# Two narrower unit widths in the expert phase, with matmuls split into column halves

### Which function is being tuned?

```python
def _clamped_swiglu(gu):
    g = jnp.minimum(gu[..., ::2], SWIGLU_LIMIT)
    lin = jnp.clip(gu[..., 1::2], -SWIGLU_LIMIT, SWIGLU_LIMIT)
    return g * jax.nn.sigmoid(SWIGLU_ALPHA * g) * (lin + 1.0)
...
    logits = (hf @ w_router).astype(jnp.float32) + b_router.astype(jnp.float32)
    top_val, top_idx = lax.top_k(logits, TOP_K)
    gates = jax.nn.softmax(top_val, axis=-1)
...
    def expert_block(args):
        tok, e = args
        xb = hf[tok]
        act = _clamped_swiglu(xb @ w_gate_up[e] + b_gate_up[e])
        return act @ w_down[e] + b_down[e]
...
    out = jnp.zeros((n_tok, D), jnp.float32).at[sorted_tok].add(sorted_gate[:, None] * y_sorted)
```

### Which lines change?

Widths 96 and 112 are added ahead of 128. In units of these widths each matmul with 128 weight columns becomes two with 64, the second writing to PSUM partitions 64 to 127; the accumulation over `k` alternates between the two. Units of 128 and more are as before. The tables of widths get a second `iota`, and the waits on their semaphore count one more.

```diff
-WIDTHS = tuple(range(P, UNIT + 1, 8))
+NARROW = (96, 112)
+WIDTHS = NARROW + tuple(range(P, UNIT + 1, 8))
+HALF = P // 2
...
+            def columns(n):
+
+                return ((0, P),) if n >= P else ((0, HALF), (HALF, HALF))
+
             def gate_up(n, u1, w1):
...
                         for k in range(KD):
-                            last = nc.tensor.matmul(gup[:, j % 4, half * UNIT:half * UNIT + n],
-                                                    w[i][:, k, c + half:c + 2 * P:2], xT[:, k, 0:n],
-                                                    start=(k == 0), stop=(k == KD - 1))
+                            for at, m_ in columns(n):
+                                last = nc.tensor.matmul(gup[at:at + m_, j % 4, half * UNIT:half * UNIT + n],
+                                                        w[i][:, k, c + 2 * at + half:c + 2 * (at + m_):2], xT[:, k, 0:n],
+                                                        start=(k == 0), stop=(k == KD - 1))
...
-                        last = nc.tensor.matmul(gup[:, i % 4, 0:n], w[s_][:, k, c:c + P], aT[:, k, 0:n],
-                                                start=(k == 0), stop=(k == FS - 1))
+                        for at, m_ in columns(n):
+                            last = nc.tensor.matmul(gup[at:at + m_, i % 4, 0:n], w[s_][:, k, c + at:c + at + m_], aT[:, k, 0:n],
+                                                    start=(k == 0), stop=(k == FS - 1))
...
-                if n == P:
+                if n <= P:
                     for q in (2, 3):
                         pe.wait_ge(xT_c[q], u1)
...
-                if n == P:
-                    with pe.If(width_of(pe, u1) == 0):
+                if n <= P:
+                    with pe.If(width_of(pe, u1) < WIDTHS.index(P) + 1):
                         turn_x(2, u1, 1)
                         turn_x(3, u1, 1)
```

More of the change, by code:

```diff
@@ L1287, in _ @@
             nc.gpsimd.iota(ef[:], [[1, E]], base=0, channel_multiplier=0, allow_small_or_imprecise_dtypes=True).then_inc(consts, 1)
-            nc.gpsimd.iota(widths[:], [[WIDTHS[1] - WIDTHS[0], len(WIDTHS) - 1]], base=WIDTHS[0], channel_multiplier=0,
+            k = len(NARROW)
+            nc.gpsimd.iota(widths[:, 0:k], [[NARROW[1] - NARROW[0], k]], base=NARROW[0], channel_multiplier=0,
+                           allow_small_or_imprecise_dtypes=True).then_inc(consts, 1)
+            nc.gpsimd.iota(widths[:, k:], [[8, len(WIDTHS) - 1 - k]], base=P, channel_multiplier=0,
                            allow_small_or_imprecise_dtypes=True).then_inc(consts, 1)
@@ L1475, in _ @@
                 pe.wait_ge(xT_c[q], 1)
-            pe.wait_ge(consts, 7)
+            pe.wait_ge(consts, 8)
             pe.wait_ge(bias_v, 1)
@@ L1521, in _ @@
             dve.wait_ge(cnt_mm, 1)
-            dve.wait_ge(consts, 6)
+            dve.wait_ge(consts, 7)
             nc.vector.tensor_copy(cnt[:], yp[:, 0, 0:E])
```

### Where does the old version spend its time?

How to read it: one execution, slowest core, us unless ns; L and a number is a source line. 1 busy time by engine, 2 the same in 40 slices (tenths; PEclk the granted TensorE clock), 3 DMA queues, 4 the chain that set the end, 5 groups by cost and what they waited for, 6 DMA issues and landing times.

```text
span 2699.8 us, 45085 instructions
## 1 busy us (share of the span) xinstructions
PE 2523.5 (93%) x17439; PEld 2235.4 (83%) x17440; DVE 930.7 (34%) x2550; ACT 589.4 (22%) x1425; POOL 266.9 (10%) x327
## 2 busy tenths in 40 slices
PE   7999996999999559999999999999999999999975
PEld 4777773566665359999999999999999999999975
DVE  1232323344443233434434343433333332232221
ACT  2121212333332202122221212222122111111101
POOL 0000001011000111101111111101101100011000
PEclk9999997999999779999999999999999999999987
DMA  8400005010000079989888888888887876666520
GB/s 294 61 9 14 0 1 215 14 55 32 32 31 31 39 259 318 299 284 294 295 286 298 292 287 295 292 287 278 283 271 261 270 255 225 225 225 223 190 63 16
DMA packets 239879, 499.50 MB, mean 185 GB/s; under 512 B 16768, under 2 KB 19352, under 8 KB 239792
## 3 DMA queue, kind: packets, MB, share of 16 engines
q1 hardware_dynamic: 223568, 452.90, 47.2%
q0 software_dynamic: 16224, 45.34, 8.4%
HBM read 460.58 MB, written 33.42 MB: 183 GB/s over the span
## 4 chain that ended last, share of the span: by engine, by line
PE 62%; issue 2%; DMA 1%; DVE 0%; POOLq 0%; POOL 0%; DVEq 0%; ACT 0%; SPq 0%; ACTq 0%
PE c_gu L1414 39%; PE c_gu L1433 19%; PE c_y L1393 2%; PE c_tr L1386 2%; DMA idx<-slots 0%; DMA xg<-h_rows,idx 0%; DMA rawd<-in_b_down 0%; POOL out L1310 0%; PE c_tr L1379 0%; POOLq L1234 0%; DVE xT L1588 0%; PE c_y L1375 0%; DVE y L1596 0%; POOLq L1242 0%; PE c_y L1367 0%
## 5 line engine op out<-in xcount | busy, mean ns | idle before, releaser
L1414 PE MATMUL c_gu<-xT,w 128*128 128x128 f32 (+8 forms) x8192 | 1063.5, 292 | 28.6 <-issue 28.6
L1414 PEld LDWEIGHTS c_gu<-xT,w 128*128 128x128 f32 x8192 | 1055.5, 197 | 30.6 <-issue 29.7
L1433 PE MATMUL c_gu<-aT,w 128*128 128x128 f32 (+8 forms) x4096 | 523.8, 288 | 0.0
L1433 PEld LDWEIGHTS c_gu<-aT,w 128*128 128x128 f32 x4096 | 513.3, 191 | 0.7
L1506 ACT ACTIVATE sg<-g 128x256 f32<-128x256 f32 x256 | 106.7, 417 | 960.5 <-DVE g L1609 960.5
L1596 DVE TENSOR_SCALAR y<-c_y,cur 128x512 f32<-128x512 f32 x128 | 93.2, 749 | 587.3 <-PE c_y L1393 587.2
L1609 DVE TENSOR_SCALAR g<-c_gu,bg 128x256 f32<-128x256 f32 x256 | 123.8, 484 | 470.4 <-PE c_gu L1414 463.2
L1511 ACT ACTIVATE yT<-c_gu,bd 128x256 f32<-128x256 f32 x256 | 121.5, 475 | 357.6 <-PE c_gu L1433 357.6
L310 PE MATMUL a_cv<-hT,w_in_sb 128*128 128x128 f32 x1536 | 176.3, 277 | 1.3 <-DVE hT L469 1.3
L310 PEld LDWEIGHTS a_cv<-hT,w_in_sb 128*128 128x128 f32 x1536 | 174.9, 194 | 1.7 <-DVE hT L469 1.7
L1306 POOL DMA_INDIRECT xg<-h_rows,idx x66 | 63.5, 962 | 936.7 <-PE c_tr L1386 869.9
(11 more groups left out here) (265 smaller groups left out, 1835.4 us busy)
## 6 DMA issues: line engine op xcount, KB each, us to landing
w<-in_w_gate_up SPq DMA_DIRECT2D x128, 2048.0 KB, 8.1
w<-in_w_down SPq DMA_DIRECT2D x64, 2048.0 KB, 8.9
xin<-in_x SPq DMA_DIRECT2D x16, 512.0 KB, 3.6
w_in_sb<-in_w_in SPq DMA_DIRECT2D x1, 6144.0 KB, 18.0
w_xkv_sb<-in_w_xkv SPq DMA_DIRECT2D x2, 2048.0 KB, 13.6
w_in_sb<-in_w_in SPq DMA_DIRECT2D x1, 4096.0 KB, 29.1
w_out_sb<-in_w_out SPq DMA_DIRECT2D x1, 4096.0 KB, 26.0
xin<-xin SPq DMA_DIRECT2D x8, 512.0 KB, 2.9
```

What stands on the lines that cost most here:

```text
L1414: last = nc.tensor.matmul(gup[:, j % 4, half * UNIT:half * UNIT + n], w[i][:, k, c + half:c + 2 * P:2], xT[:, k, 0:n], start=(k == 0), sto ...
L1433: last = nc.tensor.matmul(gup[:, i % 4, 0:n], w[s_][:, k, c:c + P], aT[:, k, 0:n], start=(k == 0), stop=(k == FS - 1))
```

### What were the times without the change?

| what | value |
|---|---|
| median of 3 | 2701.8 us (2700.95 to 2702.85) |
| profiled execution, its own time | 2701.32 us |
| its span | 2699.8 us |
| PE busy | 2523.5 us, 93% |
| PE weight loads busy | 2235.4 us, 83% |
| VectorE / ScalarE / GpSimd busy | 930.7 / 589.4 / 266.9 us |
| moved by DMA | 499.50 MB, mean 185 GB/s |
| gate-up matmuls (L1414) | 8192 records, 1063.5 us busy |
| down matmuls (L1433) | 4096 records, 523.8 us busy |
| share of the ending chain | PE c_gu L1414 39%, PE c_gu L1433 19% |

### Faster or slower?

Run time went down by 1.5%.

The kernel after took 2663.0 us (median of 4, 2657.2 to 2665.5) against 2702.3 us before: ratio 0.985, 95% interval 0.9836 to 0.9865. That is 39 us or 1.5% less; the profiled execution took 2662.3 us, its span is 2660.7 us.

The account below looks back on a forecast made before the run. TensorE's load of 128 weight columns was taken as the expert phase's bound, with weight transfers becoming the bound after the split. Eleven units saving 5.7 us each, 62 us in all, gave 2,640 us, range 2,595 to 2,722 us.

Parts of the forecast that it names:

- The load of 128 columns, not the tokens, spaces the records at 128 and below: Expert phase, TensorE: loading 128 weight columns spaces gate-up records 118.5 ns apart; 96 tokens against the full array gain almost nothing.
- If the halves run side by side, a pair takes 85 ns at 96 tokens and 99 ns at 112: Split matmuls in narrow units: streaming bounds; a 96 unit saves 12 us, a 112 unit 6.8 us, before the transfers' bound.
- Streaming costs 0.88 ns a column: Down records at 128 columns, 10.88 us per 96, taken as the streaming price behind the 85 and 99 ns estimates.
- A unit can't fall below 41.3 us: Weight transfers in narrow units: 13.8 MB at 334 GB/s become the bound; either new width saves about 5.7 us of 46.96.
- About 11 units have at most 112 tokens: Expert units of width 128: 17 average 100 tokens, 11 of them narrow enough, giving 11 x 5.7 = 62 us.
- The remaining costs, small waits and bursts of transfer, about cancel: Narrow units: small waits for gate-up's last activations and transfer bursts above 334 GB/s about cancel, leaving the 62 us sum.

### Why was the prediction right in direction and too large in size?

The prediction was 2,640 us, 62 us less than before, in a range of 2,595 to 2,722 us; 2663.0 us was measured, 39 us less.

The main cause of the gain: the two 64-column halves of a matmul load and stream at the same time. A pair of records takes 83.5 ns at 96 tokens and 96.8 ns at 112, where one record with 128 columns takes 118.5 ns whatever streams past it up to 136. A 96 unit fell from 46.96 to 35.40 us. With the new widths but whole 128-column matmuls the kernel took 2708.8 us, no gain at all.

The main cause of the missing part: the code of the 112 loop is fetched again at each of its five turns. TensorE stops twice in each, 4.1 and 4.3 us in a typical one (6.2 and 4.4 in the first), and runs the 64 records around the second stop in 5.3 to 6.5 us instead of 3.2, at a granted clock of 0.50, the 1.2 GHz level, after the idle time. The first stop is the branch back to the head of the loop: its record lasts 4.8 to 6.9 us there and 0.22 to 0.23 us in the loop of the 96 units. The turns took 51.2 to 54.8 us and 261.2 us in all, 58.6 us above five of 40.52. With 96 increments of an unused semaphore ahead of this loop, which only shift its code, the stops were gone, its units took 40.5 us and the kernel 2617.5 us.

Point by point:

- *The load of 128 columns, not the tokens, spaces the records at 128 and below.* Right. At 96 tokens and 128 columns the gate-up records kept 118.4 ns and the down records 113 ns.
- *If the halves run side by side, a pair takes 85 ns at 96 tokens and 99 ns at 112.* The times came out: 83.5 and 96.8 ns gate-up, 84.8 and 98.1 ns down, with the two halves starting 6 ns apart. The Trainium skill, "TensorE: Matmul & The Clock Gate", section on packing small matmuls, says that matmuls with outputs in different column groups run at the same time, and has 2.38 times for three of 32 columns. The trace agrees in kind; the gain here is 118.5 / 83.5 = 1.42 times, as the streaming of 96 tokens becomes the bound.
- *Streaming costs 0.88 ns a column, as 96 down records at 128 tokens take 10.88 us.* The price was close, but the reading was wrong, and that is luck. Those records are paced by the load too: with 96 tokens and whole 128-column matmuls they still took 10.86 us per 96, and in the kernel before both they and the router's records with 32 tokens start every 112 ns (the 117 ns that I read for the router count the whole duration of the last of its 16 records). What a column costs shows where many stream. In this row of the kernel before it is 111.2 us / 256 / 512 = 0.85 ns, and the pairs have 0.87 ns at 96 tokens and 0.86 ns at 112. At 128 tokens the load and the stream cost nearly the same, so the wrong one gave nearly the right price.

```profile
L328 PE MATMUL a_qk<-w_in_sb,hT 128*128 128x512 f32 x256 | 111.2, 592 | 0.0
```

- *A unit can't fall below 41.3 us, as its 13.8 MB arrive at 334 GB/s at most.* This term was mis-sized, and the limit did not bind. I scaled 294 GB/s at a DMA share of 0.88 up to a share of one. The 96 units ran at 374 GB/s and a share of 1.05, and the weights of one unit after another landed 37.1 us apart. That is still slower than TensorE used them up, in 35.4 us. The units lived on weights read ahead: the first weights of a unit landed 12.3 us before their use in the second of the six and 5.7 us before it in the sixth, so TensorE did not wait. An estimate from these landings is that the transfers would have become the bound some three such units later, at about 37 us a unit. That only six units were 96 wide kept the full saving, and nothing in the prediction says so. So a 96 unit saved 11.6 us instead of 5.7, and without the refetch a 112 unit saved 6.4.
- *About 11 units have at most 112 tokens.* Twelve, six of each width.
- *The remaining costs, small waits and bursts of transfer, about cancel.* This step failed, and it is the larger miss. I compared neither the length of a loop's code with anything nor asked what its turn does. The split doubles the matmuls, and so the code of a turn, from 833 executed instructions of TensorE to 1,601. The Trainium skill, "Runtime: NRT & Kernel Launch", section on instruction fetch mechanics, says that TensorE's instruction memory holds 2,048 instructions and is refilled in blocks of 256 or 16 KB, and that a taken branch whose target lies outside the current window of two blocks has to wait for a fetch. The packets in the trace have 16 KB. The window of two blocks does not agree with the runs: the 96 loop jumped back over its 1,601 instructions in 0.22 us, with no packet on the queue.

An estimate, with the 256 instructions to a block that the Trainium skill states in "Runtime: NRT & Kernel Launch", section on instruction fetch mechanics, shows what the place can decide. A loop of about 1,620 instructions is 6.3 blocks long and spans seven or eight of them. A second stop within a turn tells where a block ends: 27 instructions into the 112 loop of the kernel after, and 42 into the 96 loop when 75 increments stood ahead of both. By these two places, each loop that stopped, at every turn or at every other, spans eight blocks, and each one without a stop spans seven: the 96 loop of the kernel after, the 112 loop behind 96 more increments or behind the 75. That the loop fits in seven blocks and not in eight is argued from these few places and not tested by itself.

The misses pull apart: by the transfer limit I took too little from the 96 units, some 35 us (6 x 5.9), and I left out 59 us that the turns of the 112 loop cost. A twelfth narrow unit and 0.7 us more from each 112 unit add some 10 us, and a slower first 96 unit, the gap where the loops change and the units behind take as much away. That the stops were late weights is ruled out: the weights had landed 14.8 us (once) and 26 us (four times) before their use, and the stops were gone in a kernel where they landed 22 to 23 us before it, with the transfers at a share of 0.99. Open is why a misplaced loop misses at each turn at one place and at every other turn at another, where 75 increments ahead of both loops moved the stops to the 96 units and the kernel took 2654.2 us.

### What carries over to other kernels?

Where the load of 128 weight columns sets the pace of a stream with few moving columns, narrower moving data bring nothing by themselves; two halves in different output partitions do, down to the pace of their own stream. Before code in a loop on TensorE is doubled, count the instructions of a turn: here loops of 1,601 executed instructions fetched their code again or did not depending on where they started, and loops of 833 had no stop. A line of instruction packets within a running loop, beside "issue" gaps at its turns and a branch that lasts microseconds, is the sign of it. A transfer limit need not show in a short stretch: look at how far ahead of their use the data land, and whether that lead shrinks from unit to unit. Check each new width's units by themselves: here one width won 63.7 us and the other lost 21.0 us, and the total shows neither.

### What did the runs show of the hardware?

- A loop of 1,601 executed instructions turned without any fetch at one start and with nine fetches of 16 KB per turn at another; unused increments ahead of it switch between the two. The cost was 10.7 us for a typical turn (51.2 us where 40.5 would do), 8.3 us of it in two stops and about 2.2 us at the lower clock.
- The branch back to the head of a loop is where the first stop lies: its record lasted 4.8 to 6.9 us with a fetch and 0.21 to 0.23 us without.
- The first stop was longer where the transfers were busier: 4.1 to 4.3 us with the DMA share at 0.84 to 0.92, 5.7 to 6.2 us with it at 0.98 to 1.05. The second took 4.3 to 4.7 us with the share at 0.50 to 0.58 and 4.4 us with it at 1.05 in the 112 loop, so it shows no such difference there.
- With f32 and 128 weight columns, records start every 112 ns where the weights lie contiguous and every 118 ns in gate-up, which takes every other column. Whether the step between columns makes the difference was not tested.
- 96 semaphore increments in TensorE's stream, with the code blocks they bring, lengthened one gap from 1.0 to 15.9 us.
- A DMA share of 0.88 at 294 GB/s left more room than the ratio says: the same transfers reached 374 GB/s, at a share of 1.05. At that pace the weights of a unit (12.6 MB, beside 1.1 MB of tokens and results) landed every 37.1 us.
